# A decoder layer on eight cores: the sample rows' output projection in four column groups of the array

## The edit

The sample tile leaves the list of row tiles. Its 16 matmuls of a piece go to four strips of one PSUM bank, at partitions 0, 32, 64 and 96, four matmuls to a strip. Two pieces (the two halves of the contraction) are accumulated in the same bank, and then VectorE adds the four strips to the sample's accumulator, one after the other. The sample's matmuls stand behind row tile 7 in piece 0 and behind row tile 3 in the others. Banks 6 and 7 take them, and the six banks of the row tiles now carry eight tiles a piece. In the last piece the sample rows are normalised between row tiles 3 and 4, and row tile 7 is the last to be stored.

```diff
--- before.py
+++ after.py
@@ -1271,7 +1271,9 @@
         PIECES = [(512 * dc, 512, 16 * half, 16) for dc in range(4) for half in range(2)]
         TILES = [(128, xs[1040 + 128 * i:1040 + 128 * (i + 1), :], y_own[128 * i:128 * (i + 1), :], i) for i in range(8)]
         TILES += [(16, xsm, y_smp, None)]
-        OUT = [(p, ti) for p in range(8) for ti in range(9)]
+        MAIN = [(p, ti) for p in range(8) for ti in range(8)]
+        SMP_BEHIND = [7, 3, 3, 3, 3, 3, 3, 3]
+        FINALS = [0, 1, 2, 3, 8, 4, 5, 6, 7]
 
         def piece(p):
             b = (p + 1) % 2
@@ -1281,7 +1283,7 @@
             if p == 1:
                 e.wait_ge(*pe_mm.at(OF_JOB[JS + 63][2]))
             else:
-                e.wait_ge(*pe_out.at(p - 2, 8))
+                e.wait_ge(*pe_out.at(p - 2, 8 if p == 2 else 7))
             e.dma_start(out=piece(p), in_=w_out[p]).then_inc(*d_wout[p % 2].dma(p))
 
         def wout_first_pool(e, q):
@@ -1291,12 +1293,28 @@
             cols = slice(1024 * q, 1024 * (q + 1))
             e.dma_start(out=piece(0)[:, cols], in_=w_out[0][:, cols]).then_inc(*(d_wout[0].dma(0) if q == 7 else d_wout[0].dma("part", q)))
 
+        def out_sample_pe(e, p):
+
+            dc, half = p // 2, p % 2
+            W = piece(p).rearrange("p (k c) -> p k c", k=16)
+            if p == 0:
+                e.wait_ge(*dve_norm.at("sdone", 1))
+            elif p == 2:
+                e.wait_ge(*act_rows.at(19))
+            elif p in (4, 6):
+                e.wait_ge(*dve_out.at("sample", dc - 2, 3))
+            for m in range(4):
+                for q in range(4):
+                    k = 4 * m + q
+                    ins = e.matmul(bank(6 + dc % 2)[32 * q:32 * q + 16, :], lhsT=ysn[:, 16 * half + k, :], rhs=W[:, k, :],
+                                   start=(half == 0 and m == 0), stop=(half == 1 and m == 3), skip_group_check=True)
+            ins.then_inc(*pe_out(p, 8))
+
         def out_pe(e):
-            for n, (p, ti) in enumerate(OUT):
+            for n, (p, ti) in enumerate(MAIN):
                 col0, width, kt0, nkt = PIECES[p]
-                R, usrc, ydst, i = TILES[ti]
+                i = TILES[ti][3]
                 W = piece(p).rearrange("p (k c) -> p k c", k=nkt)
-                pap = bank(n % 6)[0:R, 0:width]
                 if ti == 0:
                     e.wait_ge(*d_wout[p % 2].at(p))
                 if n == 0:
@@ -1306,21 +1324,18 @@
                 elif n == 5:
                     e.wait_ge(*dve_norm.at("mean", 0))
                 elif n >= 6:
-                    e.wait_ge(*dve_out.at("sum", *OUT[n - 6]))
-                if (p, ti) == (0, 8):
-                    e.wait_ge(*dve_norm.at("sdone", 1))
+                    e.wait_ge(*dve_out.at("sum", *MAIN[n - 6]))
                 if (p, ti) == (1, 0):
                     e.wait_ge(*dve_norm.at("tile", 15))
                 for k in range(nkt):
                     kt = kt0 + k
-                    if i is None:
-                        lhsT = ysn[:, kt, :]
-                    else:
-                        lhsT = (post[kt] if kt < 16 else ysc[kt - 16])[:, OWN0 + 128 * i:OWN0 + 128 * (i + 1)]
-                    ins = e.matmul(pap, lhsT=lhsT, rhs=W[:, k, :], start=(k == 0), stop=(k == nkt - 1))
+                    lhsT = (post[kt] if kt < 16 else ysc[kt - 16])[:, OWN0 + 128 * i:OWN0 + 128 * (i + 1)]
+                    ins = e.matmul(bank(n % 6), lhsT=lhsT, rhs=W[:, k, :], start=(k == 0), stop=(k == nkt - 1))
                 ins.then_inc(*pe_out(p, ti))
                 if (p, ti) in ((0, 4), (0, 6)):
                     rows_pe(e, 18 + (ti - 4) // 2)
+                if ti == SMP_BEHIND[p]:
+                    out_sample_pe(e, p)
 
         def out_sp(e):
             last = JS + 61
@@ -1340,12 +1355,13 @@
                 elif ti == 8:
                     e.wait_ge(*dve_norm.at("sdone", 1))
                 e.dma_start(out=out_acc[ti][0:R, :], in_=usrc).then_inc(*d_res[ti].dma())
-            for ti, (R, usrc, ydst, i) in enumerate(TILES):
+            for ti in FINALS:
+                R, usrc, ydst, i = TILES[ti]
                 e.wait_ge(*dve_out.at("final", ti))
                 e.dma_start(out=ydst, in_=out_acc[ti][0:R, :]).then_inc(*d_y.dma(ti))
 
         def out_add_dve(e, p, ti):
-            n = 9 * p + ti
+            n = 8 * p + ti
             col0, width, kt0, nkt = PIECES[p]
             R = TILES[ti][0]
             oa = out_acc[ti][0:R, col0:col0 + width]
@@ -1354,9 +1370,24 @@
             e.wait_ge(*pe_out.at(p, ti))
             e.tensor_tensor(out=oa, in0=oa, in1=bank(n % 6)[0:R, 0:width], op=ALU.add).then_inc(*dve_out("sum", p, ti))
 
+        def out_sample_dve(e, dc):
+            oa = out_acc[8][0:16, 512 * dc:512 * (dc + 1)]
+            if dc == 0:
+                e.wait_ge(*d_res[8].at())
+            e.wait_ge(*pe_out.at(2 * dc + 1, 8))
+            for q in range(4):
+                if q:
+                    e.wait_ge(*dve_out.at("sample", dc, q - 1))
+                e.tensor_tensor(out=oa, in0=oa, in1=bank(6 + dc % 2)[32 * q:32 * q + 16, :], op=ALU.add).then_inc(*dve_out("sample", dc, q))
+
+        def summed(ti):
+
+            return dve_out.at("sample", 3, 3) if ti == 8 else dve_out.at("sum", 7, ti)
+
         def out_final_dve(e, ti):
             R = TILES[ti][0]
-            sscol = ss[0:R, 2 + ti % 2:3 + ti % 2]
+            at = 2 + FINALS.index(ti) % 2
+            sscol = ss[0:R, at:at + 1]
             e.wait_ge(*act_out.at("square", ti))
             e.tensor_scalar(out=sscol, in0=sscol, scalar1=1.0 / D, scalar2=EPS, op0=ALU.mult, op1=ALU.add).then_inc(*dve_out("mean", ti))
             e.wait_ge(*act_out.at("root", ti))
@@ -1369,23 +1400,27 @@
 
         def out_dve(e):
             for p in range(1, 8):
-                for ti in range(9):
+                for ti in range(8):
                     out_add_dve(e, p, ti)
                     if p == 7 and ti >= 1:
                         out_final_dve(e, ti - 1)
-            out_final_dve(e, 8)
+                    if p % 2 and ti == SMP_BEHIND[p]:
+                        out_sample_dve(e, p // 2)
+                    if p == 7 and ti == 4:
+                        out_final_dve(e, 8)
+            out_final_dve(e, 7)
 
         def out_act(e):
             e.wait_ge(*d_rows[0].at(18))
             e.wait_ge(*d_rows[1].at(19))
-            for ti in range(9):
+            for n, ti in enumerate(FINALS):
                 R = TILES[ti][0]
-                sscol = ss[0:R, 2 + ti % 2:3 + ti % 2]
-                e.wait_ge(*dve_out.at("sum", 7, ti))
-                if ti >= 2:
-                    e.wait_ge(*dve_out.at("final", ti - 2))
-                if ti >= 1:
-                    e.wait_ge(*act_out.at("square", ti - 1))
+                sscol = ss[0:R, 2 + n % 2:3 + n % 2]
+                e.wait_ge(*summed(ti))
+                if n >= 2:
+                    e.wait_ge(*dve_out.at("final", FINALS[n - 2]))
+                if n >= 1:
+                    e.wait_ge(*act_out.at("square", FINALS[n - 1]))
                 e.activation(out=jrow[0:R, :], in_=out_acc[ti][0:R, :], func=AF.Square, accum_out=sscol).then_inc(*act_out("square", ti))
                 e.wait_ge(*dve_out.at("mean", ti))
                 e.activation(out=sscol, in_=sscol, func=AF.Sqrt).then_inc(*act_out("root", ti))
@@ -1630,7 +1665,6 @@
                 sc_norm_tile_dve(e, f)
                 if f % 2:
                     out_add_dve(e, 0, f // 2)
-            out_add_dve(e, 0, 8)
             out_dve(e)
 
         def gpsimd_program(e):
@@ -1680,7 +1714,7 @@
             e.wait_ge(*d_rows[1].at(19))
             e.wait_ge(*d_state_out[0].at(14))
             e.wait_ge(*d_state_out[1].at(15))
-            e.wait_ge(*d_y.at(8))
+            e.wait_ge(*d_y.at(7))
 
         with nc.Block() as block:
             @block.tensor
```

## The program it belongs to

```python
out = jnp.concatenate([y_ssd, y_sc], axis=-1) @ w_out    # (rows, 4096) @ (4096, 2048)
u = u + out
...
y_prompt = rmsnorm(u_p, final_norm_w)[:, N_META:]         # 1024 rows of it on each core
y_sample = rmsnorm(u_s, final_norm_w)                     # 16 rows of it on each core
```

## The kernel as it stood

| what | value |
| --- | --- |
| time, median of 3 (lowest, highest) | 1433.93 us (1432.59, 1439.41) |
| span of the profiled execution (slowest core; all cores 1414.5 to 1433.6) | 1433.6 us |
| PE busy | 1335.6 us, 93% |
| DVE busy | 854.4 us, 60% |
| L1320 in the chain that ended last | 13% of the span |
| residual of row tile 7 (DMA in the chain) | 1195.52 us, for 17.90 us |
| VectorE's addition behind it (L1355) | 1213.58 us, for 0.70 us |
| granted clock of PE, 1200:1209 / 1209:1214 / 1214:1220 / 1220:1234 us | 1.00 / 0.83 / 0.57 / 1.00 |
| granted clock of PE, 1234:1390 and 1390:1422 us | 1.00 and 1.00 |
| one addition of 128 x 512 (L1355), DVE | 0.69 us |
| one addition of 16 x 512 (L1355), DVE | 0.68 us |
| final scaling of 16 x 2048 (L1367), DVE | from 1428.36 us, 2.34 us |
| from issue to landing: y_own (1 MB), y_smp (128 KB) | 3.9 us, 2.5 us |
| from issue to landing: a piece of w_out (median of 7) | 13.3 us |

### One profiled run, no edit

One profiled execution on the slowest core, in us unless ns is written; L12 is line 12 of the kernel. 1 busy time (PEld: TensorE's weight loads), 2 busy tenths in 40 slices (PEclk: granted clock), 3 DMA queues, 4 the chain that ended last, 5 costly groups with the idle time before them and its releaser, 6 DMA issues.

```text
span 1433.6 us, 25169 instructions; the slowest of 8 cores (1414.5 to 1433.6 us)
## 1 busy us (share of the span) xinstructions
PE 1335.6 (93%) x8867; PEld 797.8 (56%) x8934; DVE 854.4 (60%) x1783; ACT 596.2 (42%) x1083; POOL 184.6 (13%) x217
## 2 busy tenths in 40 slices
PE   4899999999998989898989799999998988999996
PEld 2465555666665555555656466666665643444442
DVE  5558875465466666766588986776664374122117
ACT  5568774575444464463454234434432110000004
POOL 0100000000011121122561111111121000000000
PEclk9989999999999999999999999999999999999999
DMA  8856533344031122127467789999997376222326
GB/s 235 172 131 126 142 77 60 61 73 82 26 60 32 31 40 50 31 39 155 79 143 164 138 179 183 190 185 207 190 186 160 54 188 169 59 59 59 66 52 239
DMA packets 72162, 163.95 MB, mean 114 GB/s; under 512 B 4027, under 2 KB 39227, under 8 KB 66789
## 3 DMA queue, kind: packets, MB, share of 16 engines
q0 software_dynamic: 20160, 81.93, 34.6%
q1 hardware_dynamic: 51506, 80.01, 19.3%
q10 hardware_dynamic: 372, 0.38, 0.1%
HBM read 217.44 MB, written 27.32 MB: 171 GB/s over the span
## 4 chain that ended last, share of the span: by engine, by line
PE 75%; DVE 10%; DMA 7%; issue 4%; ACT 3%; DVEq 0%; SPq 0%; ACTq 0%; POOLq 0%
PE ps L469 52%; PE ps L1320 13%; DMA s_big<-xs 3%; DVE s_post L990 1%; DVE s_post L1064 1%; PE ps L688 1%; DMA ssm_smp<-s_post 1%; PE ps L684 1%; DVE s_post L833 1%; DVE s_big L1156 1%; DMA s_Sf<-scr 1%; PE ps L686 1%; DVE s_gi L1108 1%; ACT s_Sb L1389 1%; DMA s_Wp<-w_cols 1%
## 5 line engine op out<-in xcount | busy, mean ns | idle before, releaser
L469 PE MATMUL ps<-s_big,s_Wp 128*128 128x352 bf16 x4992 | 770.7, 315 | 22.9 <-DVE s_tsb L1175 11.1
L469 PEld LDWEIGHTS ps<-s_big,s_Wp 128*128 128x128 bf16 x4992 | 490.0, 99 | 288.8 <-issue 26.9
L536 DVE SCALAR_TENSOR_TENSOR s_big<-s_big,s_cvec 128x1040 f32<-128x1040 f32 (+1 forms) x132 | 173.2, 1312 | 50.1 <-ACT s_big L510 40.6
L448 POOL DMA_DIRECT2D s_Wp<-w_cols x124 | 67.2, 543 | 711.2 <-PE ps L469 671.9
L469 PE MATMUL ps<-s_post,s_Wp 128*128 128x512 bf16 x619 | 143.8, 388 | 7.5 <-DVE s_ss L317 3.0
L990 DVE SCALAR_TENSOR_TENSOR s_post<-s_Sf,s_smp_f,s_post 128x128 f32<-128x128 f32 x256 | 96.0, 375 | 56.9 <-ACT s_post L979 34.0
L1320 PE MATMUL ps<-s_Wp,s_gi 128*128 128x512 bf16 x500 | 112.7, 385 | 7.5 <-DVE s_big L1355 4.8
L1320 PE MATMUL ps<-s_Wp,s_post 128*128 128x512 bf16 x501 | 110.8, 379 | 0.6
L993 DVE SCALAR_TENSOR_TENSOR s_junk<-s_post,s_Sf 128x128 f32<-128x128 f32 x256 | 91.2, 356 | 28.9 <-DVE s_post L990 0.5
L469 PEld LDWEIGHTS ps<-s_post,s_Wp 128*128 128x128 bf16 x640 | 63.0, 100 | 81.0 <-issue 13.3
L1355 DVE TENSOR_TENSOR s_big<-s_big,ps 128x512 f32<-128x512 f32 x48 | 32.7, 685 | 114.8 <-PE ps L1320 95.2
(11 more groups left out here) (247 smaller groups left out, 1374.4 us busy)
## 6 DMA issues: line engine op xcount, KB each, us to landing
s_Wp<-w_cols POOLq DMA_DIRECT2D x124, 512.0 KB, 6.8
ssm_smp<-s_post SPq DMA_DIRECT2D x16, 1024.0 KB, 9.0
s_Wp<-w_out POOLq DMA_DIRECT2D x7, 2048.0 KB, 13.3
s_gi<-xs SPq DMA_DIRECT2D x12, 1024.0 KB, 7.7
s_Sf<-scr SPq DMA_DIRECT2D x16, 512.0 KB, 13.6
s_big<-xs SPq DMA_DIRECT2D x6, 1024.0 KB, 24.5
y_own<-s_big SPq DMA_DIRECT2D x6, 1024.0 KB, 3.9
s_Sf<-xs SPq DMA_DIRECT2D x2, 1024.0 KB, 11.9
```

The costliest lines, as they stand in the source:

```text
L448: e.dma_start(out=Wp[:, 2048 * s:2048 * (s + 1)], in_=w_cols[col_tile(col)]).then_inc(*d_w[s].dma(j))
L469: ins = e.matmul(bank(bk)[:, 0:c1 - c0], lhsT=Wslot[s][:, kt, :], rhs=src[:, kt, c0:c1], start=(kt == 0), stop=(kt == 15))
L536: e.scalar_tensor_tensor(out=acc[rb][:, lo:hi], in0=raw[rb][:, i + lo:i + hi], scalar=cw(i, ct), in1=acc[rb][:, lo:hi], op0=ALU.mult, op1= ...
```

## A guess before measuring

The prediction took PE (TensorE) to bound the stage, with VectorE pacing the end of the last piece. Its terms summed as 1433.9 - 19.3 - 1.2 + 3.6 = 1417.0 us, range 1413 to 1424.

## Timing with the edit

New time over old: 0.9899, so faster.

| | before | after |
| --- | --- | --- |
| median | 1433.93 us (1432.59 to 1439.41, 5 runs) | 1419.1 us (1415.85 to 1426.31, 5 runs) |
| ratio, with 95% interval | | 0.9899 (0.9878 to 0.9921) |
| span of the profiled execution | 1433.6 us (core 4) | 1424.8 us (core 1) |
| spans of its eight cores | 1414.5 to 1433.6 us | 1402.7 to 1424.8 us |

The kernel became 1.0% faster, by 14.5 us. The profiled execution of after is the longest of its five, and its slowest core is another one than before: core 1 reached the projection at 1170.6 us, core 4 of before at 1161.8 us. The cores reach it at times that differ by 15 us in the profile of before and by 19 us in that of after, and the order changes from run to run, so comparing the two slowest cores says little.

The account below looks back on a forecast made before the run.

Parts of the forecast that it names:

- A sample group in four strips: In each piece, the 16 sample matmuls overlap fully across four strips: about 1.0 us a group, 1.5 at most.
- the time of seven row tiles, less that of five short groups: Between the wait in piece 1 and piece 7: 7 x 3.47 - 5 x 1.0 = 19.3 us less.
- 1.2 us more of low clock behind the wait: Four tiles behind the 4.85 us gap took 2.4 us more than at full pace; half, 1.2 us, counted as gain.
- The wait in front of piece 1 would grow: Before piece 1, the 2.00 us gap grows to about 4.5 and may cost the same there as the other gap.
- The end would give back 3.6 us: In the last piece, paced by VectorE, strip additions, the sample's norm and a larger closing store give back about 3.6 us.
- strips that do not overlap: Sample groups take 3.5 us each, leaving about 1430 us; no chance of its own stated.
- weight loads that stand exposed: Strips run one by one with each 0.09 us load exposed: 4.9 us a group, about 1438 us; slower had 0.02.

## Looking back

### Why the prediction held, and where one step missed

The main cause is shown. For each piece of the weight, TensorE does 16 matmuls of the 16 sample rows. They took 3.55 us in one strip of the array and take 0.97 us in four, since the strips stream at the same time. With two strips they took 1.83 us. With the sample tile in its new banks but in a single strip, the kernel was as slow as before (ratio 0.9988, 0.9963 to 1.0014). From that kernel to the one that differs from it by the four strips and their additions alone, the output projection became 11.5 us shorter in the mean of the cores (263.5 to 252.0 us). With four strips the kernel was 1.0 to 1.2% faster wherever the group stood in the piece (ratio 0.9899 behind the fourth row tile, 0.9897 behind the last) and in whatever order the strips were listed (0.9884 one strip after the other).

The forecast was 1417.0 us; 1419.1 us was measured, inside the range of 1413 to 1424. Point by point:

- A sample group in four strips would take about 1.0 us. It took 0.97 us. The evidence was weak, the joint time of eight 64-wide matmuls of another line that alternate between two halves (0.42 us where a serial run would need 0.60 us), and it held. The Trainium skill, "TensorE: Matmul & The Clock Gate", section "Part 3: Packing small matmuls — row/col tiling", gives 2.38 times for three column strips. The measurements here agree: two strips give 3.55 / 1.83 = 1.94 times and four 3.55 / 0.97 = 3.66 times.
- Piece 1 would still wait for the sum of row tile 7, so that between this wait and piece 7 the time of seven row tiles, less that of five short groups, would fall away (19.3 us), and 1.2 us more of low clock behind the wait. This is the step that missed. It took the slowest core of one profile for the kernel. On that core the way from piece 1 to piece 7 did fall by 22.8 us (195.0 to 172.2 us). But five of the eight cores had no such wait before, and none had it after: there only six groups of 2.58 us were to be had, and 15.5 us came where the clock stayed up. The mean over the cores is 16.7 us, against 20.5 us predicted, so this term was 3.8 us too large.
- The wait in front of piece 1 would grow and might take its toll in clock. It did grow, from 0 to 2.0 us on the eight cores to 2.3 to 4.2 us, and on two of eight cores piece 1 then took 1.6 to 1.7 us longer, with a granted clock of 0.72 over the 6 us behind a wait of 3.86 us. With piece 0's group put back into one strip, so that it took 3.55 us again, this was gone on all eight cores, and the kernel was no slower (ratio 0.9894). TensorE was not the limit in piece 0: VectorE's norm of the short-convolution rows is. So of eight faster groups the first was worth nothing, and the last stands in a piece that VectorE ends.
- The end would give back 3.6 us: four additions and the sample's norm ahead of the last row tile, and a larger closing store. It gave back 3.8 us (42.9 to 46.7 us from the start of the last piece to the end, in the mean). With three of the last four additions left out it was 44.5 us, so 2.2 us of it are those; with the sample group behind the last row tile and the sample stored last it was 45.2 us, so 1.5 us are the place.
- The rivals of strips that do not overlap (3.5 us a group, about 1430 us) and of weight loads that stand exposed (4.9 us a group, about 1438 us) did not come: a group took 0.97 us.

By the mean core the stage became 16.7 - 3.8 + 0.1 = 13.0 us shorter, where the forecast had 16.9 us; the medians of the times differ by 14.5 us. The interval of the ratio (0.9878 to 0.9921) allows 11.3 to 17.5 us, so the two agree within the noise. It also means that the forecast came within 2.1 us in part by luck: measured by the stage it was 3.9 us off, nearly all of it in the one term.

### What to carry to other kernels

A matmul with few output columns (here 16 of 128) is paid by the 512 columns that stream through it: in one strip 16 of them took 3.55 us, 0.22 us each, where a full-width one takes 0.216 us. So the cost falls with the number of strips that the output is spread over, and the sum of the strips is cheap if another engine has time for it: count the matmuls of the fullest strip. Before adding up what each faster group saves, look at which engine ends each stage: here the first group's gain went into a wait, and the last one's additions landed on VectorE's path. And with cores that run apart, take the saving of a stage from all cores of the profile, not from the slowest alone, as that one may carry a wait that the others lack.

### What the hardware showed that I had not expected

- The order of the strips in the program hardly matters: with all four matmuls of a strip listed in a row, a group of 16 took 1.00 us against 0.97 us taken in turn, with four in flight within the first 0.1 us.
- Passing from full-width matmuls to four strips and back costs little. The group took 0.97 us, of which 4 x 0.216 = 0.86 us are the streaming of one strip, and the four row tiles ahead of it take 13.90 us instead of 13.83 us. That leaves some 0.2 us for both seams, and with one or two strips it is the same within 0.02 us: a piece takes 31.28 us with one strip and 28.70 us with four, which is 144 and 132 times 0.216 us and 0.2 us more.
- Less work for TensorE in front of a wait can lower its clock behind it. With the first group in four strips two of eight cores lost 1.6 to 1.7 us in piece 1, behind waits of 3.86 and 4.19 us; with that group in one strip none did. In four more kernels with a short first group 20 of 32 cores lost 1.3 to 2.9 us, behind waits of 2.52 to 5.03 us. Waits of up to 3.26 us also went by without a loss, so the length of the wait alone does not tell.
